# A two-layer diffusion trunk on one core: the router with 20 stationary columns, the second norm turned over four banks by two engines, modulation products spread anew, and new joints between the stages

**Profiler page.** The page is one execution under the profiler, slowest core; times in us unless marked ns, Lnnn a source line. Parts: engine busy times, 40 slices in busy tenths (PEclk is TensorE's granted clock), DMA queues, the critical chain, the costliest instruction groups (busy, mean ns, idle before and its releaser), DMA issues. The chain is left out here.

```text
span 2634.2 us, 33813 instructions
## 1 busy us (share of the span) xinstructions
PE 2467.3 (94%) x11748; PEld 1946.9 (74%) x11749; DVE 2058.7 (78%) x2682; ACT 1273.2 (48%) x1774; POOL 8.2 (0%) x16
## 2 busy tenths in 40 slices
PE   5799989999999998999989998899999999899997
PEld 1488756888888875778767885688888887777875
DVE  1499446888888874799888984588888887589988
ACT  2244244343434331788766434444344343287876
POOL 0000000000000000000000000000000000000000
PEclk8799998999999998999999998899999999799998
DMA  8988776767667666699877876387676765289985
GB/s 354 376 306 293 276 277 229 290 242 253 239 237 255 223 213 273 248 333 377 294 297 255 295 250 238 131 311 249 228 253 221 262 234 196 77 290 339 373 293 224
DMA packets 116660, 698.36 MB, mean 265 GB/s; under 512 B 24876, under 2 KB 30924, under 8 KB 33712
## 3 DMA queue, kind: packets, MB, share of 16 engines
q1 hardware_dynamic: 115792, 695.42, 72.8%
q10 hardware_dynamic: 736, 1.11, 0.1%
HBM read 691.97 MB, written 4.52 MB: 264 GB/s over the span
## 5 line engine op out<-in xcount | busy, mean ns | idle before, releaser
L592 ACT ACTIVATE high_w<-raw_w 128x1024 fp32r<-128x1024 f32 x900 | 937.7, 1054 | 789.2 <-PE bank L1664 676.9
L995 DVE TENSOR_TENSOR low_w<-raw_w,high_w 128x1024 fp32r<-128x1024 f32 x900 | 1071.5, 1210 | 172.5 <-ACT high_w L592 165.6
L1662 PE MATMUL bank<-high_w,in_high 128*128 128x512 f32 (+1 forms) x1600 | 624.3, 390 | 14.7 <-DVE low_w L995 11.6
L1663 PE MATMUL bank<-low_w,in_high 128*128 128x512 f32 (+1 forms) x1600 | 619.7, 387 | 0.0
L1664 PE MATMUL bank<-high_w,in_low 128*128 128x512 f32 (+1 forms) x1600 | 619.5, 387 | 0.0
L1662 PEld LDWEIGHTS bank<-high_w,in_high 128*128 128x128 f32 x1600 | 302.7, 189 | 89.1 <-issue 27.7
L1024 DVE SCALAR_TENSOR_TENSOR gate_mod_acc<-gate_mod_w,cond,gate_mod_acc 128x512 f32<-128x512 f32 x480 | 339.5, 749 | 23.2 <-issue 2.3
L1664 PEld LDWEIGHTS bank<-high_w,in_low 128*128 128x128 f32 x1600 | 302.7, 189 | 61.0
L1663 PEld LDWEIGHTS bank<-low_w,in_high 128*128 128x128 f32 x1600 | 302.7, 189 | 59.5
L2068 PE MATMUL bank<-high_w,win_high 128*128 128x512 f32 x512 | 205.0, 400 | 11.7 <-issue 9.0
L2070 PE MATMUL bank<-high_w,win_low 128*128 128x512 f32 x512 | 202.0, 394 | 0.0
(11 more groups left out here) (238 smaller groups left out, 2613.8 us busy)
## 6 DMA issues: line engine op xcount, KB each, us to landing
raw_w<-in_w_gate SPq DMA_DIRECT2D x128, 1024.0 KB, 4.9
raw_w<-in_w_exp_gate_up SPq DMA_DIRECT2D x128, 1024.0 KB, 5.8
mod_w<-in_w_mod SPq DMA_DIRECT2D x96, 1024.0 KB, 7.3
raw_w<-in_w_in SPq DMA_DIRECT2D x64, 1024.0 KB, 5.9
gate_mod_w<-in_w_mod SPq DMA_DIRECT2D x64, 1024.0 KB, 6.9
raw_w<-in_w_exp_down SPq DMA_DIRECT2D x64, 1024.0 KB, 5.4
in_mod_w<-in_w_mod SPq DMA_DIRECT2D x32, 1024.0 KB, 7.2
raw_w<-in_w_branch SPq DMA_DIRECT2D x32, 1024.0 KB, 4.9
```

The lines of the kernel that those rows point to most:

```text
L592: act.activation(high_w[:, part, ks, 0:width], raw_w[:, slot, ks, 0:width], ACT.Copy).then_inc(high_ready, 1)
L995: dve.tensor_tensor(low_w[:, part, ks, 0:width], raw_w[:, slot, ks, 0:width], high_w[:, part, ks, 0:width].bitcast(F32), ALU.subtract).the ...
L1662: pe.matmul(out, highs[:, kk, t, :], high_w[:, part, k, 0:width], start=start, stop=False)
L1663: pe.matmul(out, highs[:, kk, t, :], low_w[:, part, k, 0:width], start=False, stop=False)
```

**Old kernel.**

| what | us |
|---|---|
| three runs | 2633.46, 2631.28, 2635.73 |
| the profiled execution | 2635.94 |
| its span, first to last instruction | 2634.2 |
| PE busy in the span | 2467.3 |
| DVE busy | 2058.7 |
| ACT busy | 1273.2 |
| mean granted PE clock | 0.95 |

**Reference program.**

```python
sh1, sc1, g1, sh2, sc2, g2 = modulation(cond, w_mod, b_mod)   # silu(cond) @ w_mod + b_mod, split in 6
h = rmsnorm(x, norm1_g) * (1 + sc1) + sh1
...
x = x + g1 * merge_branches(h, (o_a, o_b, o_c, o_f), w_branch, w_gate, b_gate, w_out)
h2 = rmsnorm(x, norm2_g) * (1 + sc2) + sh2
x = x + g2 * hier_moe(h2, ...)

def hier_moe(h, ...):                  # 4 groups of 4 experts
    pg = softmax(t @ w_rg + b_rg);  g_idx = top_1(pg)
    le = (t @ w_re + b_re).reshape(-1, 4, 4)[g_idx];  pe_top, e_idx = top_2(softmax(le))
    w = pe_top / sum(pe_top) * pg_top
    hid = silu(t @ w_eg) * (t @ w_eu)              # 16 experts of width 256
    return (hid * combine) @ w_ed
```

**Patch.**

1. **Router.** `router_raw` becomes `router_flat`, the same 16 x 20 columns in one row with 12 zeros behind. `route_parts` replaces `route_logits`: 32 router columns stand (20 of the block and 12 of the next), `by_token_t` moves with 128 columns, and the four blocks of a group go to the four quarters of a bank's rows. After the last group DVE copies both banks (`router_parts`), and two matmuls with a folding matrix of 20 columns add the quarters up, giving the logits.
2. **Norm.** DVE scales quarters of 512 columns (six of the eight, ACT the last two of the sample tile). Transposes go over four banks (5, 6, 2, 3). DVE scales and shifts the prompt's groups, ACT the sample's.
3. **Modulation in layer 0.** Of the 16 units 4 stand in the norm, 4 among the turns back, 8 between the sort's steps (`SORT_UNITS`). The two early expert splits there move behind the last of them.
4. **Joints.** `keep_clock` issues matmuls whose result nobody reads: 12 ahead of `turn_merged`, 24 ahead of the norm, 9 ahead of the last `back`, 20 ahead of layer 1's first quarter. The last expert's tail moves behind the first two splits of the down projection, and its turn on PE behind the first `down_units`. `turn_quarter(0, 0)` moves behind the first chunk. ACT copies four turns back, not two, ahead of the router's exponentials. PE's four register loads of the counts move from behind the sort to its second step.

```diff
+    SORT_UNITS = (0, 0, 1, 1, 1, 1, 1, 3)
+        norm_banks = (banks[5], banks[6], banks[2], banks[3])
@@ ScalarE
+                act.wait_ge(root_ready, 2 * l + 2)
+                for g in (2, 3):
+                    cols = slice(g * COLS, (g + 1) * COLS)
+                    act.activation(normed[:, SAMPLE, cols], x[:, SAMPLE, cols], ACT.Copy, scale=rstd[:, SAMPLE:SAMPLE + 1]).then_inc(act_normed, 1)
+                for g in range(KB):
+                    act.wait_ge(norm_turned, 2 * KB * l + 2 * g + 2)
+                    for k in range(KB):
+                        kk = g * KB + k
+                        done = act.activation(by_token_t[:, kk, SAMPLE, :], norm_banks[(2 * g + 1) % 4][:, k * P:(k + 1) * P], ACT.Identity,
+                                              bias=mod[:, l, 48 + kk, SAMPLE:SAMPLE + 1], scale=scale_t[:, kk, SAMPLE:SAMPLE + 1])
+                    done.then_inc(act_full, 1)
...
                 at.rounds(act, GROUP_N, experts)
-                gate_values((l * LAYER_CHUNKS + LAYER_CHUNKS - DOWN + 1) % 2, 0)
-                hid_copy.bank = 1
-                hid_copy(NE - 1)
...
                                 at.next("sorted_out")
+                                gate_values((first_pair + 1) % 2, 2)
+                                hid_copy.bank = 1
+                                hid_copy(NE - 1)
@@ VectorE, norm2
+                for g, t in ((0, 0), (0, 1), (1, 0), (1, 1), (2, 0), (3, 0)):
+                    cols = slice(g * COLS, (g + 1) * COLS)
+                    dve.tensor_scalar(normed[:, t, cols], x[:, t, cols], rstd[:, t:t + 1], None, ALU.mult).then_inc(normed_ready, 1)
...
+                dve.wait_ge(parts_summed, l + 1)
+                for t in range(TILES):
+                    dve.tensor_copy(router_parts[:, t, :], banks[4 - 3 * t][:, 0:P]).then_inc(parts_ready, 1)
+                mod_step(len(mod_stage(l, "norm")) * UPC // 4)
@@ TensorE
+            def keep_clock(bank, operand, products):
+                for _ in range(products):
+                    pe.matmul(bank[:, :], operand[:, 0:P], operand, start=True, stop=True)
+
+            def route_parts(i):
+                t, g = i % 2, i // 2
+                for k in range(KB):
+                    kk = g * KB + k
+                    done = pe.matmul(banks[4 - 3 * t][32 * k:32 * k + 32, 0:P], router_flat[:, 20 * kk:20 * kk + 32],
+                                     by_token_t[:, kk, t, :], start=g == 0, stop=g == KB - 1)
                 return done
...
+                for i in range(4):
+                    turn_normed(i)
                 for i in range(2 * KB):
+                    pe.wait_ge(act_full if i % 2 else norm_full, KB * l + i // 2 + 1)
+                    done = route_parts(i)
+                    if i + 4 < 2 * KB:
+                        turn_normed(i + 4)
+                    elif i == 2 * KB - 1:
+                        done.then_inc(parts_summed, 1)
+                    if i % 2:
+                        mod_step(mods)
+                pe.wait_ge(parts_ready, TILES * (l + 1))
+                for t in range(TILES):
+                    done = pe.matmul(banks[4][:, 2 * P + t * 32:2 * P + t * 32 + 20], router_parts[:, t, :], router_fold[:, :], start=True, stop=True)
+                done.then_inc(routed, 1)
...
                 if l:
+                    pe.wait_ge(added, NCH * l - 1)
+                    keep_clock(turn_banks[0], hid_low[:, 0:2, :, :].rearrange("p k t n -> p (k t n)"), 20)
                     turn_quarter(l, 0)
...
+                keep_clock(turn_banks[0], in_high[:, 0:2, :, :].rearrange("p k t n -> p (k t n)"), 12)
                 pe.wait_ge(chunk_read, at.done("chunk"))
                 turn_merged()
                 w_out()
...
                 pe.wait_ge(router_in, 32 * (l + 1))
-                norm2(len(mod_stage(l, "norm")) * UPC // (2 * KB))
-                mod_step(0)
+                keep_clock(turn_banks[0], in_high[:, 0:2, :, :].rearrange("p k t n -> p (k t n)"), 24)
+                mods = len(mod_stage(l, "norm")) * UPC // 16
+                norm2(l, mods)
...
                     done.then_inc(sort_summed, 1)
+                    if q == 1:
+                        counts = [pe.value_load(spans[0:1, 1, g * PER:g * PER + 1], min_val=0, max_val=2 * P) for g in range(GROUP_N)]
+                    if q:
+                        mod_step(mods * SORT_UNITS[q])
+                mod_step(0)
...
+                            if at.first and h == 0 and g == 0:
+                                hid_turn(1, 1)
+                            if at.first and h == 0 and g == 1:
+                                pe.wait_ge(hid_stored, at.done("hid"))
...
+                keep_clock(banks[2 * (at.done("chunk") % 2)], hid_high[:, 0:2, :, :].rearrange("p k t n -> p (k t n)"), 9)
                 back(back_banks[1], GROUP_N - 1, at.done("chunk"))
```

More of the change, by code:

```diff
@@ L863, in copy_back @@
                     act.activation(by_token[:, i % 2, i // 2 * COLS:(i // 2 + 1) * COLS], banks[i % 2][:, :], ACT.Copy).then_inc(back_copied, 1)
-                for i in range(2):
+                for i in range(KB):
                     copy_back(i)
@@ L881, in _ @@
                     act.activation(by_slot[:, 2 * q:2 * q + 2, :], src, ACT.Copy).then_inc(slots_kept, 1)
+                    if mod_stage(l, "norm"):
+                        continue
                     if q == EARLY[0]:
@@ L884, in _ @@
                     if q in EARLY:
+                        split_early((q - EARLY[0]) % HALVES)
+                if mod_stage(l, "norm"):
+                    mods_done()
+                    for q in EARLY:
                         split_early((q - EARLY[0]) % HALVES)
@@ L1110, in norm2 @@
                     for k in range(KB):
                         kk = g * KB + k
-                        done = dve.tensor_scalar(by_token_t[:, kk, t, :], turn_banks[i % 2][:, k * P:(k + 1) * P],
-                                                 scale_t[:, kk, t:t + 1], mod[:, l, shift + kk, t:t + 1], ALU.mult, ALU.add)
+                        done = dve.tensor_scalar(by_token_t[:, kk, PROMPT, :], norm_banks[2 * g % 4][:, k * P:(k + 1) * P],
+                                                 scale_t[:, kk, 0:1], mod[:, l, 48 + kk, 0:1], ALU.mult, ALU.add)
@@ L1505, in _ @@
                 done.then_inc(windows_ready, 1)
-                for _ in range(2 * KB):
-                    mod_step(len(mod_stage(l, "turn back")) * UPC // (2 * KB))
-                mod_step(0)
+                mod_step(len(mod_stage(l, "norm")) * UPC // 4)
                 for q in range(NK // 2):
@@ L1514, in _ @@
                     dve.tensor_tensor(win_low[:, 2 * q:2 * q + 2, :], src, win_high[:, 2 * q:2 * q + 2, :].bitcast(F32), ALU.subtract).then_inc(slots_low, 1)
-                    if q in EARLY:
+                    if not mod_stage(l, "norm"):
+                        if q in EARLY:
+                            split_early((q - EARLY[0]) % HALVES)
+                    elif q:
+                        mod_step(SORT_UNITS[q])
+                if mod_stage(l, "norm"):
+                    mod_step(0)
+                    for q in EARLY:
                         split_early((q - EARLY[0]) % HALVES)
@@ L1576, in _ @@
                 at.rounds(dve, GROUP_N, experts)
-                hidden((first_pair + 1) % 2, NE - 1)
-                hid_rest(NE - 1, 1)
                 def sorted_rest(pair):
@@ L1615, in down_pair @@
                                 at.next("sorted_rest")
+                                hidden((first_pair + 1) % 2, NE - 1)
+                                hid_rest(NE - 1, 1)
                             if g == 2:
@@ L1756, in _ @@
             pe.wait_ge(cond_ready, 1)
-            turn_quarter(0, 0)
             for g in range(KB):
@@ L1761, in _ @@
                 mod_turn()
-                if g:
-                    turn_quarter(0, g)
+                turn_quarter(0, g)
                 mod_units(UPC)
```

89 lines of the change are left out of this document (36 added, 53 removed).

**After the run.** Run time went down by 1.6%.

The changed kernel takes 2590.41 us (median of three runs, 2590.18 to 2591.12) where the kernel before takes 2633.46: ratio 0.9837, 95% interval 0.9815 to 0.9859. Run again later beside the experiments it gave 0.9828 (0.9805 to 0.9851). The forecast was 2594.9 us in a range of 2584 to 2607.

What follows compares the result with a forecast made beforehand. PE, busy 2467 of 2634 us, was taken as the bound, with its joint idle, low clock and movable work to win. Terms summed to 38.6 us off the median 2633.46: 2594.9 us, range 2584 to 2607.

Steps and rivals of the forecast that it cites:

- Layer 1's routing: Layer 1's second norm up to the sort: logits 10.5 us earlier, less 0.2 for register loads, 10.3 us won.
- Layer 0's routing: Layer 0's second norm to first expert: modulation units spread out, first expert 13.2 us earlier, 12.5 us after cold stretches.
- Does the clock hold?: In the norms: back-to-back transposes and 128-column products were expected to keep PE at the full clock behind the fillers.
- Fillers' clock in `w_out`: Turns ahead of `w_out` and its first matmuls in both layers run at the full clock: 4.9 us won.
- First chunk of layer 1: Layer 1's first quarter turns and nine matmuls behind them run at the full clock: 2.3 us won, bounds 1.0 to 2.7.
- Last `back`: Four matmuls at 0.23 us instead of 0.43 in layer 0, hardly any in layer 1: 1.1 us won.
- Joints: Experts to down projection: PE goes on with `down_units`, 2.5 us won in each layer, 5.0 in all (2 to 8).
- Start: Kernel start: modulation units go as they land, no longer held behind `turn_quarter(0, 0)`: 2.5 us won (0 to 3).
- Rival A: Low clock returns in the norms, parts and turns take about twice as long: 2603 us, chance 0.16.
- D: Rival: fillers run at the low clock, which stays down behind them up to the sorts: slower, 2655 us, chance 0.03.
- B: Rival: layer 0's spread units win little, PE waits for DVE within the sort, DMA idles: 2605 us, chance 0.13.
- C: Rival: joints give all, 5.4 us and 2.2 us of low clock each, no new gap: 2586 us, chance 0.07.

Runs made afterwards that it cites:

- E5: Changed kernel with the router's products as before (tokens stationary, 20 router columns moving, no folding products): 2606.65 us, ratio 0.9883.
- E3: Changed kernel with `turn_quarter(0, 0)` back in front of the first modulation unit: 2591.65 us, ratio 0.9846 against the kernel before.
- E4: Changed kernel with the last expert's tail back between experts and down projection: 2596.99 us, ratio 0.9856 against the kernel before.
- E6: Changed kernel with all 16 modulation units of layer 0 back in the second norm, four behind each group: 2605.94 us, ratio 0.9887.
- E8: Changed kernel with 52 unused 128x2 products in PE's wait at the very start, which move PE's later code on: 2596.43 us, ratio 0.9842.
- E9: Changed kernel with the last expert's `hid_turn` moved into the middle of `down_units` of group 0, both layers: 2585.95 us, ratio 0.9809.
- E11: Changed kernel with 38 unused 128x2 products, 20 and 18 in two early waits, which move PE's later code on: 2598.37 us, ratio 0.9854.
- E2: Changed kernel without the 24 `keep_clock` matmuls ahead of each norm, other fillers kept: 2588.33 us, ratio 0.9829 against the kernel before.
- E1: Changed kernel without any of its `keep_clock` fillers (12, 24, 9, 20): 2600.09 us, ratio 0.9867 against the kernel before.
- E7: The kernel before with only the four fillers (12, 24, 9, 20) added: 2620.97 us, ratio 0.9937 against the kernel before.

**Why the prediction was right, and where its terms were not.**

The time was right within 4.5 us, but by terms that offset each other. Predicted 38.6 us; the spans differ by 44.8.

- **Layer 1's routing, 10.3 us predicted, 10.6 measured** (56.2 to 45.6 from `w_out` to first expert). The mechanism was right: router products on 32 stationary columns, quarters, two engines (E5). The size came right by two errors: the logits came 11.9 us earlier, not 10.5 (`route_parts` cost 0.36 us a group, not 0.5), and 1.3 us were lost behind them, where I had 0.2. In five other traces with the same code in this stage (E3, E4, E6, E8, E9) it takes 47.8 to 48.2 us, with 17 us of low clock instead of 10, and in E11 45.6 again; so the hit was partly chance.
- **Layer 0's routing, 12.5 predicted, 13.9 measured**: sort at 31.8 us instead of "near 30", first expert at 61.2 instead of "near 62". E6 confirms that the spread units carry it. The second trace won 15.3 us.
- **Does the clock hold?** Yes, 1.00 in both norms. But I put the fillers down as its condition; E2 shows that it comes back without them, and that in layer 0 the 24 cost more (1.6 to 2.9) than they bring (0.85).
- **Fillers' clock in `w_out`, 4.9 predicted, 4.0 in the traces** (3.1 in layer 0, 0.9 in layer 1; 3.3 by E1). `w_out` has two lengths, 21.7 and 23.3 us, in kernels of the same code there: PE waits 1.57 us ahead of it, and the clock falls behind that or not. In the second trace of the changed kernel the two layers have changed places.
- **First chunk of layer 1, 2.3 predicted, mis-sized**: about 0.4 us in the chunk and 0.7 ahead of it. The step that failed is "the quarter's turns 0.3 and nine matmuls of 0.2" (which add up to 2.1, not 2.3): I had covered the first wait and not the three behind it (1.30, 1.48 and 1.83 us), in which the clock fell again. Last `back` 1.1: 0.4.
- **Joints, 5.0 predicted, 7.0 measured (E4)**, 9.4 as the traces stand (E7's fillers alone shorten these stages by 2.7). The mechanism came exactly as written, with a gap of 2.89 us where 3 was forecast. What failed is "counting DVE, which is full here, about 3.2" and the 0.7 off for the clock: a later start of DVE's stream did not eat into the gain.
- **Start, 2.5 predicted, 0.4 in the first trace, 2.8 in the second**: not settled (1.5 by the averages beside E3). In the first trace the dip of the earlier trace rows was gone (share 0.98 from 20 to 40 us), but others came in its place (0.94 from 60 to 80), and the stage ended as before. I had counted a dip of one stretch as a gain at the end of 110 us without a reason.
- **Experts, nothing predicted, 4.0 measured** (4.5 in layer 0, -0.6 in layer 1; in the second trace 1.7 and -0.3). Layer 0 lost the stall at the jump, worth 4.9 us, and low clock at the start of the experts takes part of that back. Neither the sum nor a rival held it. Without these 4.0 us the span would have been near 2593 and the forecast still in its range.

Rival A (low clock in the norms) and D did not come; of B's mechanism the waits for DVE within layer 0's sort came, but were small (0.59, 0.70 and 0.81 us), and there was no wait for `mod_w`; C came in part at the joints. What stays open: why the clock falls in some short waits in one execution and not in the next, which moves stages by 1.6 us each; whether that alone puts single executions 10 to 18 us apart was not shown.

**What to carry to other kernels.**

Make the operand with few columns the stationary one, and look at the weight loads' rows before the matmuls': undoing that cost 15 us here, about as much as undoing the spread of the modulation units. A filler that holds the clock through one stage may only move the fall to the next, so ask where the path is longer. When a trace shows PE idle on "issue" behind a jump, compare stages and not whole times, since an edit of the code ahead of it can make up to 5 us come or go; an instruction packet in the DMA queues at that moment proves nothing, look for it in a trace without the stall too. And take one kernel's trace twice before reading 2 us out of a stage.

**What the runs showed of the hardware.**

- A PE program's layout costs: 1.7 to 3.4 us of idle at one jump (11 of 28 passes), by the place of the code modulo 256 instructions; by the corrected count both layers of E11 came as foretold. The bounds (stall from 182 to 46, none from 70 to 166) are where traces lie; between them nothing was tried, and the 256 is an assumption that fits. An instruction packet of 16 KB starts within 0.8 us of the jump in all 28.
- A float32 product of 128x2 leaves two weight loads and two matmuls. It takes 0.44 us at the low clock, in which weight loads run throughout; E11's second pad, where the granted clock was 0.50:

```profile
107.24 7.84 PE L1804 MATMUL bank<-const 128*128 128x2 f32 x36 [6.07 <-ACT pick L668]
```

  The 52 of E8 took 0.43 us each at the very start, where no trace here holds a record of the clock (E8's begins at 33 us).
- At the higher clock eight weight loads of 32 columns take 0.16 us and eight of 128 columns 0.97 us; at the lower the latter take 1.83 us (E5).
- The clock came back from 0.50 to 1.00 behind transposes and one group of products (E2), and fell while PE ran turns and 20-column products back to back (E5).
